# Projection tiles moved between the steps of three attention sections

**Profiler page.** How to read it: one execution, slowest core, us unless ns; L and a number is a source line. 1 busy time by engine, 2 the same in 40 slices (tenths; PEclk the granted TensorE clock), 3 DMA queues, 4 the chain that set the end, 5 groups by cost and what they waited for, 6 DMA issues and landing times.

```text
span 3395.2 us, 36971 instructions
## 1 busy us (share of the span) xinstructions
PE 3277.1 (97%) x14532; PEld 2105.3 (62%) x14532; DVE 1471.4 (43%) x2922; ACT 684.9 (20%) x1422; POOL 148.8 (4%) x106
## 2 busy tenths in 40 slices
PE   8999998999999999999999999999999999999998
PEld 3446345433433575765865888857467478568887
DVE  2352114212113646736644554346484375255533
ACT  2132111000002415413121000033361231210000
POOL 4400010000000100000000000000000000000000
PEclk9998998999999999999999999999999999999999
DMA  6110634999996121120221222221202112222221
GB/s 247 40 66 26 225 125 165 409 409 409 408 409 261 40 88 49 37 76 32 75 87 62 87 87 101 94 73 58 75 8 87 57 57 97 71 75 87 87 93 68
DMA packets 118635, 433.42 MB, mean 128 GB/s; under 512 B 13120, under 2 KB 13888, under 8 KB 117696
## 3 DMA queue, kind: packets, MB, share of 16 engines
q1 hardware_dynamic: 114768, 417.91, 33.0%
q10 hardware_dynamic: 3696, 13.16, 1.0%
HBM read 427.87 MB, written 3.15 MB: 127 GB/s over the span
## 4 chain that ended last, share of the span: by engine, by line
PE 85%; DVE 6%; DMA 4%; ACT 2%; issue 1%; DVEq 1%; POOL 0%; ACTq 0%; SPq 0%
PE bank L605 83%; DMA ring<-in_stream 2%; PE bank L1171 2%; DMA arena<-in_stream 2%; DVE arena L2088 1%; DVE arena L2113 1%; DVE arena L2110 1%; DVEq L2087 0%; ACT arena L1469 0%; DVE bank L2079 0%; ACT arena L1432 0%; DVE arena L2138 0%; DVE arena L2105 0%; DVE bank L2075 0%; ACT arena L1502 0%
## 5 line engine op out<-in xcount | busy, mean ns | idle before, releaser
L605 PE MATMUL bank<-arena 128*128 128x256 f32 (+14 forms) x5448 | 954.8, 389 | 36.3 <-ACT arena L1469 9.1
L605 PEld LDWEIGHTS bank<-arena 128*128 128x128 f32 (+4 forms) x5448 | 610.1, 173 | 324.8 <-issue 184.1
L605 PE MATMUL bank<-h,ring 128*128 128x256 f32 (+1 forms) x2000 | 672.8, 491 | 3.0 <-ACT rstd L1512 1.7
L605 PEld LDWEIGHTS bank<-h,ring 128*128 128x128 f32 x2000 | 384.2, 193 | 263.0 <-issue 230.8
L605 PE MATMUL bank<-arena,ring 128*128 128x256 f32 (+2 forms) x1888 | 513.5, 426 | 5.0 <-DVE y L1793 3.5
L605 PEld LDWEIGHTS bank<-arena,ring 128*128 128x128 f32 (+1 forms) x1888 | 336.8, 186 | 165.7 <-issue 122.4
L605 PE MATMUL bank<-ring,arena 128*64 128x512 f32 (+2 forms) x1184 | 282.7, 603 | 22.3 <-ACT arena L1315 11.5
L605 PE MATMUL bank<-y,ring 128*128 128x256 f32 (+1 forms) x800 | 253.9, 473 | 1.5 <-DVE y L1874 1.5
L605 PE MATMUL bank<-y,arena 128*128 128x256 f32 (+1 forms) x1032 | 231.8, 381 | 0.0
L1652 POOL TENSOR_TENSOR sq<-sq 128x512 f32<-128x512 f32 (+1 forms) x62 | 78.9, 1273 | 3179.8 <-ACT sq L1296 3179.8
L605 PEld LDWEIGHTS bank<-ring,arena 128*64 128x64 f32 (+2 forms) x1184 | 90.6, 139 | 203.9 <-issue 157.3
(11 more groups left out here) (299 smaller groups left out, 2445.1 us busy)
## 6 DMA issues: line engine op xcount, KB each, us to landing
ring<-in_stream SPq DMA_DIRECT2D x629, 512.0 KB, 4.6
arena<-in_stream SPq DMA_DIRECT2D x168, 512.0 KB, 12.8
x<-in_xT ACTq DMA_DIRECT2D x1, 2048.0 KB, 11.0
arena<-in_memT ACTq DMA_DIRECT2D x2, 1024.0 KB, 6.3
outT<-h ACTq DMA_DIRECT2D x8, 256.0 KB, 2.1
arena<-in_ctxT ACTq DMA_DIRECT2D x1, 1024.0 KB, 5.8
y<-in_inv ACTq DMA_DIRECT2D x1, 1024.0 KB, 4.8
memory_kv<-arena ACTq DMA_DIRECT2D x1, 1024.0 KB, 3.9
```

Of the source, the lines that this page charges most:

```text
L605: ins = pe.matmul(out, lhsT, rhs, start=start, stop=stop, skip_group_check=loose)
```

**Old kernel.**

- time, median of 3 runs: 3393.14 us (3391.33 to 3394.71)
- profiled execution, its own time: 3396.96 us
- its span: 3395.2 us
- TensorE matmul busy: 3277.1 us (97%)
- VectorE busy: 1471.4 us (43%)
- ScalarE busy: 684.9 us (20%)
- chain that ended last: TensorE 85%, VectorE 6%, DMA 4%, ScalarE 2%
- mean granted TensorE clock: 0.981

**Task.**

```python
for l in range(2):
    h = rmsnorm(x, norm_mix[l])
    (a_q, a_k, a_v, b_q, b_kc, b_vc, b_ks, b_vs, b_kw, b_vw, b_g,
     c_qa, c_kv, c_kr, g_br) = jnp.split(h @ w_in[l], offsets, axis=-1)
    o_a = swa_mixer(a_q, a_k, a_v, ...)            # window of 128 keys, with sinks
    o_b = nsa_mixer(b_q, b_kc, b_vc, b_ks, b_vs, b_kw, b_vw, b_g, ...)
    o_c = mla_mixer(c_qa, c_kv, c_kr, ...)
    merged = g[:, :, 0] * (o_a @ w_br_a[l]) + g[:, :, 1] * (o_b @ w_br_b[l]) + g[:, :, 2] * (o_c @ w_br_c[l])
    x = x + merged @ w_out[l]
...
# nsa_mixer, for each block of 128 queries
o = gate0 * attention(q, k_cmp, v_cmp) + gate1 * attention(q_rot, rope(ks), vs) + gate2 * attention(q_rot, rope(kw), vw)
# mla_mixer
q = (rmsnorm(q_lat, q_norm) @ w_q_b)      # q_nope and q_pe = rope(...)
kv = (rmsnorm(kv_lat, kv_norm) @ w_kv_b)  # k_nope and v; k_pe = rope(k_rot)
s = (q_nope . k_nope + q_pe . k_pe) * scale, causal softmax, times v
```

**Patch.** In each of the three sections the projection tiles that the first units do not read are made behind the steps of those units, half a tile to two tiles per step. In the first section the value tile of the last 128 tokens is made ahead and the other three in steps 0-1, 3-4 and 8-9. In the second, the keys' tiles and the first two query tiles come first, and the last of six tiles is made in steps 0 to 2; the compressed unit of the last query tile becomes the last of that tile's nine units. In the third, two key tiles and all four value tiles go into steps 0 to 2. VectorE and ScalarE empty these tiles between their own steps. Tiles that would collide with the section's banks get fixed banks (6 and 7). The sigmoid of the second section's gates runs after the first section. The order of the weights in the stream follows; those lines are left out here.

```diff
-    ("lat", 5), ("kr", 1), ("q_fm", 8), ("k_fm", 4), ("v_mla", 4),
+    ("lat", 5), ("kr", 1), ("mla", 16),
...
+LAY_SHIFT = [-(LAY_BASE[l] + LAYS[l][0]["b_f2"]) % 3 for l in range(LAYERS)]
+MLA_TILES = [("rope", 0), ("swapped", 0), ("rope", 1), ("swapped", 1), ("nope", 0), ("nope", 1), ("nope", 2), ("nope", 3),
+             ("key", 0), ("key", 1), ("value", 0), ("value", 1), ("key", 2), ("value", 2), ("value", 3), ("key", 3)]
+MLA = {tile: i for i, tile in enumerate(MLA_TILES)}
+LAY_FIXED = {LAYS[0][0]["v"] + 1: 6, LAYS[0][0]["v"] + 2: 7, LAYS[0][0]["v"] + 3: 6, LAYS[0][0]["b_f2"] + 1: 7}
+LAY_FIXED.update({LAYS[0][0]["mla"] + MLA[tile]: b for tile, b in ((("value", 2), 6), (("value", 3), 7), (("key", 3), 6))})
...
             def bank(self, n):
-                return bank[:, BANK0 + (self.base + n + self.shift) % BANKS, :]
+                return bank[:, self.fixed.get(n, BANK0 + (self.base + n + self.shift) % BANKS), :]
...
+                last = qt == TT - 1
+
+                def compressed():
+                    out.append(dict(sec=1, qt=qt, nk=4 * CB, nb=1, kind="cmp", sink=None, gate=0, end=last,
+                                    s=[(g, slice(CB * t, CB * t + CB), Q[half[g], t, now], kcmp[half[g], :], True, True)
+                                       for t in range(4) for g in range(2)],
+                                    pv=[(half[g], slice(P * t, P * t + P), vcmp[:, t, half[g]], g, slice(0, P),
+                                         t == 0 and not last, last) for t in range(4) for g in range(2)]))
+                if not last:
+                    compressed()
                 for t in range(4):
                     for branch in (1, 2):
                         pair(1, qt, P * (qt + 1), "causal",
                              [[(Q[r, 4 + t, now], K[r, branch - 1, 0:P * (qt + 1)]) for r in half]],
                              [[vtok[:, j, P * branch + r.start:P * branch + r.stop] for j in range(qt + 1)] for r in half],
-                             [(r, slice(P * t, P * t + P)) for r in half], first=False, final=branch == 2,
-                             gate=(3 * t + branch, 3 * (t + 4) + branch), end=t == 3 and branch == 2)
+                             [(r, slice(P * t, P * t + P)) for r in half],
+                             first=last and t == 0 and branch == 1, final=branch == 2 and not last,
+                             gate=(3 * t + branch, 3 * (t + 4) + branch), end=t == 3 and branch == 2 and not last)
+                if last:
+                    compressed()
...
+            def token_part(n, quads, lhs, ks, width):
+
+                for k in ks:
+                    ins = mm(N[0].bank(n)[:, 0:width], lhs(k), quads[k][:, 0:width], k == 0, k == len(quads) - 1)
+                if ks[-1] == len(quads) - 1:
+                    ins.then_inc(N[0].made_sem, 1)
...
-                def attend(sec, second=None):
...
+                            if ready is not None:
+                                ready(s)
...
+                            if values is not None:
+                                values(s - 3)
...
+                        if behind is not None:
+                            behind(s)
...
-                gemm_tok(no("v"), lambda k, m: h[:, k, P * m:P * m + P], TT, KD, 408)
-                N[0].wait_taken(pe, no("v", 3))
-                attend(0)
+                begin(no("v"))
+                v_quads = [W.tile(4) for _ in range(KD)]
+
+                def v_tile(i, ks):
+                    m = 3 - i
+                    token_part(no("v", i), v_quads, lambda k: h[:, k, P * m:P * m + P], ks, 408)
+
+                def v_behind(s):
+                    if s == 3:
+                        N[0].wait_taken(pe, no("v", 0))
+                    if s == 8:
+                        pe.wait_ge(o_out, l * 16 + 1)
+                    if s in (0, 1, 3, 4, 8, 9):
+                        i, half = {0: (1, 0), 1: (1, 1), 3: (2, 0), 4: (2, 1), 8: (3, 0), 9: (3, 1)}[s]
+                        v_tile(i, range(4 * half, 4 * half + 4))
+                    if s == 9:
+                        W.done()
+
+                def v_values(i):
+                    if i % 4 == 0 and i < 12:
+                        N[0].wait_taken(pe, no("v", i // 4 + 1))
+                v_tile(0, range(KD))
+                N[0].wait_taken(pe, no("a_fm", 4))
+                attend(0, values=v_values, behind=v_behind)
...
-                for j in range(2):
-                    gemm(no("b_f2", j), xh, KD)
+                gemm(no("b_f2", 0), xh, KD)
                 pe.wait_ge(cmp_taken, l + 1)
-                attend(1, lambda: N[0].wait_taken(pe, no("b_f2", 1)))
+
+                def b_ready(s):
+                    if s in (0, 2):
+                        N[0].wait_taken(pe, no("b_f1", s // 2))
+                    if s == 2:
+                        N[0].wait_taken(pe, no("b_f2", 0))
+                    if s == 6:
+                        N[0].wait_taken(pe, no("b_f2", 1))
+
+                def b_behind(s):
+                    n = no("b_f2", 1)
+                    if s == 0:
+                        N[0].wait_taken(pe, no("b_f1", 1))
+                    if s < 3:
+                        for k in ((0, 1, 2), (3, 4, 5), (6, 7))[s]:
+                            ins = mm(N[0].bank(n), W.tile(), xh(k), k == 0, k == KD - 1)
+                    if s == 2:
+                        ins.then_inc(made2, 1)
+                        W.done()
+                attend(1, ready=b_ready, behind=b_behind)
...
-                for j in range(8):
-                    gemm(no("q_fm", j), lambda k: lat[:, k, :], 3)
+
+                def mla_tile(kind, i):
+                    n = no("mla", MLA[kind, i])
+                    if kind == "key":
+                        gemm(n, lambda k: lat[:, 3 + k, :], 2)
+                    else:
+                        gemm(n, lambda k: lat[:, k, :], 3)
+
+                for kind, i in MLA_TILES[0:8]:
+                    mla_tile(kind, i)
                 pe.wait_ge(lat_normed, 2 * l + 2)
-                for j in range(4):
-                    gemm(no("k_fm", j), lambda k: lat[:, 3 + k, :], 2)
-                gemm_tok(no("v_mla"), lambda k, m: lat[:, 3 + k, P * m:P * m + P], TT, 2, 512)
-                N[0].wait_taken(pe, no("v_mla", 3))
-                pe.wait_ge(kheads_made, l + 1)
-                attend(2)
+                for i in range(2):
+                    mla_tile("key", i)
+                value_quads = [W.tile(4) for _ in range(2)]
+
+                def value_tile(m):
+                    token_part(no("mla", MLA["value", m]), value_quads, lambda k: lat[:, 3 + k, P * m:P * m + P], range(2), 512)
+                W.held = True
+
+                def mla_taken(kind, i):
+                    N[0].wait_taken(pe, no("mla", MLA[kind, i]))
+
+                def mla_ready(s):
+                    if s == 0:
+                        pe.wait_ge(kheads_made, l + 1)
+                    if s < 4:
+                        mla_taken("key", s)
+
+                def mla_behind(s):
+                    if s == 0:
+                        value_tile(0)
+                        value_tile(1)
+                    if s == 1:
+                        mla_tile("key", 2)
+                        mla_taken("value", 1)
+                        value_tile(2)
+                    if s == 2:
+                        value_tile(3)
+                        mla_taken("value", 2)
+                        mla_tile("key", 3)
+                        W.held = False
+                        W.done()
+                attend(2, ready=mla_ready, behind=mla_behind)
...
+                attend(0)
                 N.wait_taken(act, no("v", 3))
                 act.activation(sgate, vtok[:, :, 384:408], ACT.Sigmoid).then_inc(sgate_made, 1)
-                attend(0)
...
-                    rotated("b_f2", j, range(4))
-                attend(1)
+                rotated("b_f2", 0, range(4))
+                attend(1, lambda s: rotated("b_f2", 1, range(4)) if s == 2 else None)
...
-                N.wait_made(act, no("v_mla", 3))
...
-                for m in range(TT):
-                    take(N, no("v", m), vtok[:, m, :], width=408)
-                dr()
-                dve.wait_ge(sgate_made, l + 1)
-                attend(0)
+                def v_taken(m):
+                    take(N, no("v", m), vtok[:, 3 - m, :], width=408)
+                v_taken(0)
+                attend(0, lambda s: v_taken({1: 1, 5: 2, 10: 3}[s]) if s in (1, 5, 10) else None)
...
-                    i = 2 * int(name[-1]) + j
+                    i = (2 * int(name[-1]) + j + 4) % 6
...
-                    b_tile("b_f2", j)
-                attend(1)
+                dve.wait_ge(sgate_made, l + 1)
+                attend(1, lambda s: b_tile("b_f2", s // 3) if s in (0, 3) else None)
...
-                for j, (kind, i) in enumerate(Q_TILES):
-                    n = no("q_fm", j)
+
...
```

(66 more changed lines are left out.)

**Outcome.** The kernel needs nearly the same time, 0.29% less.

The kernel after takes 3382.88 us (median of 7 runs, 3376.36 to 3389.49) where the kernel before takes 3392.48 us: 9.6 us less, a ratio of 0.9971 with a 95% interval of 0.9960 to 0.9983. The kernel is faster, as forecast, and the time lies inside the range of 3354 to 3385 us, near its upper end; but the gain is 9.6 us where 25 us were forecast, less than half. The traced executions stand further apart than the medians: 3396.96 us before, which is 4.5 us over its median, and 3381.07 us after, 1.8 us under its median.

The account below looks back on a forecast made before the run. TensorE was taken to bound the kernel, busy for 3277.1 of 3395.2 us. Gains of 14 us in the first sections, 7 in the second, 3 and 1 in the third sum to 25 us: 3368 us, range 3354 to 3385.

Parts of the forecast that it names:

- First section, forecast 7 us a layer: Start of the first attention section: of at most some 11 us idle time and slow clock, 7 us go in each layer.
- 16.6 us of moved work: First section: the moved tiles' 16.6 us of TensorE work is more than enough for the fill and steps up to the ninth.
- Second section, forecast 3.5 us a layer: Second section's start: 3.39 us idle and 3.7 us of slow clock, of which 3.5 us are won in each layer.
- half: Second section: with VectorE busy and ScalarE's 2.39 us rotation falling between exponentials, half comes back, leaving 3.5 us a layer.
- Third section, forecast 3 and 1 us: Third section's start: 0.81 us idle and 5 us of slow clock in the first layer; 3 us won there, 1 in the second.
- The idle of the last units stays: First section's end: TensorE's idle time at the last units is not removed by the moved tiles; no size given.
- The feared slower end: Copies and rotations between softmax steps lengthen the VectorE and ScalarE chain, TensorE waits more: about 3405 us; chance of slower 0.05.

**Why the prediction had the sign, and 25 us for 10.**

The change gains because at the section starts TensorE now has projection work until the first probabilities come back, and the clock stays at 1.00 at the starts of the first and third sections, where it was 0.68 and 0.74 in the kernel before. The clock by itself is near half of it: with products of constants, whose results nothing reads, in the waits at the section starts of the kernel before, and no tile moved, the kernel was 4.4 us faster (ratio 0.9985, interval 0.9976 to 0.9994), where the change won 9.6 us. The forecast was 25 us. Of the 15.4 us between them, 4.9 belong to the first sections and 3.7 to the second; the third sections gave 1.0 us more than forecast, and the rest of the kernel was 1.5 us longer in the two traces. The last 6.3 us are the distance of the two traced executions from their medians: the terms were read from an execution of the kernel before that was 4.5 us slower than its median, and the traced execution after was 1.8 us faster than its own. So the traces differ by 15.9 us and the medians by 9.6.

- **First section, forecast 7 us a layer: 4.4 and 4.7 in the traces.** The forecast took 7 of some 11 us, 6.4 us of idle time and 4.1 us of slow clock. The step that failed is that 16.6 us of moved work would be more than enough for the waits up to the ninth step. TensorE still idles 5.9 and 5.8 us there, where it idled 7.0 and 7.1 us, so only 1.1 and 1.2 us of idle time went; the other 3.3 and 3.5 us are busy time that became shorter, at a clock of 1.00 for 0.91. The work is enough in sum, but it stands in lumps: a step with half a tile lasts 4.75 us on TensorE, and VectorE waits 2.8 and 2.5 us in two of them, while the steps without a tile keep VectorE's pace of 2.2 to 2.7 us, with waits of 0.55, 0.77, 0.28, 0.55 and 0.98 us on TensorE. Work in one step does not fill the wait of another, because the units are chained two or three steps apart. With the last two tiles spread a quarter per step these waits fell from 3.1 to 1.35 us a layer; the section won only 0.7 and 1.2 us by it, since the smaller pieces cost some 0.2 us per cut and there are four cuts more. The kernel took 3377.89 us with that, but the interval of its ratio (0.9935 to 0.9968) overlaps with that of the change (0.9960 to 0.9983).

- **Second section, forecast 3.5 us a layer: 2.0 and 1.4.** That VectorE and ScalarE would give something back was forecast, and the failed step is the size, "half". The last query tile's rotation, 2.4 us on ScalarE and 2.7 us on VectorE, came into a chain in which VectorE works for some 2.8 of TensorE's 3.1 us a unit. So the wait moved from the section's start to the seventh step, 0.86 and 3.02 us, and took the clock with it (0.83 there and 0.92 behind it, in the second layer). With most of that rotation left out the section was 5.4 and 7.3 us shorter than after the change and the kernel took 3367.28 us.

- **Third section, forecast 3 and 1 us: 3.1 and 1.9.** The sum of this term held, in part by luck. In the first layer, between two points of the same work that lie clear of the slow stretches at its two ends (merge products at 1411.83 us before and 1407.95 us after, transposes of a late unit at 1599.32 and 1589.78 us), the kernel after is 5.7 us shorter. That is nearly all of the 0.8 us of idle time and 5 us of slow clock, of which the forecast took 3. Slow merge products in front and slow last units took 2.6 us of it back.

- **The ends of the sections were in no term.** "The idle of the last units stays" was right for the idle time, but the clock also falls there, before the change as after it, and not in every execution. The first eight records of the merge behind a section take 1.99 us at full clock and up to 3.78 us otherwise; for the six sections together they take 17.9 us in the trace of the kernel before and 18.7 and 19.7 us in two traces of the kernel after. So the ends made the gain smaller by some 1 to 2 us in these traces, and they are not the main reason for the shortfall. They are a loss that the change left standing: with short products of constants in the waits of the last units all six ends stayed at 1.00, and the kernel took 3375.09 us where the unfilled one beside it took 3383.23.

The feared slower end, copies and rotations that lengthen the softmax chain by more than is won, did happen in part in the second section, and nowhere did it exceed the gain.

The Trainium skill, "TensorE: Matmul & The Clock Gate", section "What's actually happening", also says that the number of slow products at a kernel's start differs between runs of one kernel. The traces show the like in the middle of this one: the merge behind the first layer's first section started at a clock of 1.00 in one trace of the kernel after and at 0.84 in another.

**What to carry to other kernels.**

Work moved into a pipeline fills only the steps in which it stands, so count its pieces step by step against the wait of each step, and give the engine that empties them the same count: a tile whose rotation finds no slack on VectorE moves the wait instead of removing it. Read the granted clock at every seam between stages, in the kernel before too and also where the waits are short, since the work behind a seam can pay for them a second time (here up to 3.78 us for 1.99). Before reading a gain of a few microseconds off two traces, compare the traced execution with the median of its kernel.

**What the runs showed of the hardware beyond that.**

Short waits can go ahead of a fall of TensorE's clock. At the end of the second section in the first layer no wait of the last ten microseconds is longer than 0.74 us (0.59, three of 0.32, and 0.74 us), and the clock of the last 6 us was 0.73 and of the next 6 us 0.70. With products of constants in these waits it stayed at 1.00. The waits alone do not decide it: the second layer of the same trace has the same ones at this place, and there the clock was 1.00, as it was in the first layer of the kernel before. The filler costs little where it stands in a wait: the first sections became 0.1 to 0.5 us longer by it, and the kernel as a whole some 8 us faster.
